# Value projections with the weights held and 272 tokens moving, followed by transposes

## The diff under test

The value columns are projected as the others are: 128 columns of weights held, 272 tokens moving, three jobs (va0, vb0, vb1) in place of four. ScalarE copies the result to `v_cols`; one projection later TensorE turns it in three fp32 transposes into a further bank (a job "vt"), and ScalarE copies that to the token rows of `v_all`.

```diff
--- before.py
+++ after.py
@@ -142,10 +142,10 @@
 LAG = 3
 
 WARM_STEPS, WARM_PRODUCTS = 4, 2
-PROJECTIONS = ["qa0", "qa1", "qa2", "qa3", "ka0", "va0", "va1", "qb0", "qb1", "kb0", "kb1", "vb0", "vb1", "uc0",
-               "uc1"]
-
-CHUNK_ENDS = ["qa1", "qa3", "va1", "qb1", "kb1", "vb1", "uc1"]
+PROJECTIONS = ["qa0", "qa1", "qa2", "qa3", "ka0", "va0", "qb0", "qb1", "kb0", "kb1", "vb0", "vb1", "uc0", "uc1"]
+
+CHUNK_ENDS = ["qa1", "qa3", "va0", "qb1", "kb1", "vb1", "uc1"]
+VALUES = ["va0", "vb0", "vb1"]
 
 
 def normed(name):
@@ -241,8 +241,8 @@
         for name in PROJECTIONS:
             add(("z", l, name))
             if waiting:
-                add(("st", l, waiting))
-            waiting = name if normed(name) else None
+                add(("st" if normed(waiting) else "vt", l, waiting))
+            waiting = name if normed(name) or name in VALUES else None
         add(("kd", l, 0))
         add(("kd", l, 1))
         if l == 0:
@@ -447,6 +447,8 @@
         v_all = part([P, 3, 2 * HD + B_HEADS * B_V])
         mix_lo = place("mix_lo", [P, KT, T], arena_base + arena_at[0], F32R)
         arena_at[0] += KT * T
+
+        v_cols = place("v_cols", [P, len(VALUES), T], arena_base + arena_at[0] - KT * T)
         square = part([P, 2, T])
         PADDED = N_META + T
         pool_u = part([P, 2, PADDED])
@@ -814,27 +816,13 @@
                 key = ("z", l, name)
                 kind, j = name[:2], int(name[2])
                 o = open_job(key)
-                if kind in ("va", "vb"):
-                    chunk = ("in", l, 2 if kind == "va" else 5)
-                    for tile, at in [(META, 0), (REAL0, 256)] if j == 0 else [(REAL1, 0)]:
-                        t0, t1 = TOKENS[tile]
-                        for k in range(KT):
-                            q, m = divmod(k, SLOTS)
-                            if m == 0:
-                                w_h, w_l = unit(chunk, q)
-                            dst = o[0:t1 - t0, at:at + CW]
-                            pe.matmul(dst, h_hi[0][:, k, t0:t1], w_h[:, m, :], start=k == 0, stop=False)
-                            pe.matmul(dst, h_hi[0][:, k, t0:t1], w_l[:, m, :], start=False, stop=False)
-                            ins = pe.matmul(dst, h_lo[:, k, t0:t1], w_h[:, m, :], start=False, stop=k == KT - 1)
-                            if j == 1 and k == SLOTS - 1:
-                                ins.then_inc(unit_read, 1)
+                chunk, at = {"qa": (j // 2, j % 2), "ka": (2, 0), "va": (2, 1), "qb": (3, j), "kb": (4, j),
+                             "vb": (5, j), "uc": (6, j)}[kind]
+                t0 = first_token(l) if kind[0] == "q" else 0
+                if name == "qa0":
+                    ins = first_products(o, ("in", l, 0), h_hi[0], h_lo, t0, 2 * l)
                 else:
-                    chunk, at = {"qa": (j // 2, j % 2), "ka": (2, 0), "qb": (3, j), "kb": (4, j), "uc": (6, j)}[kind]
-                    t0 = first_token(l) if kind[0] == "q" else 0
-                    if name == "qa0":
-                        ins = first_products(o, ("in", l, 0), h_hi[0], h_lo, t0, 2 * l)
-                    else:
-                        ins = products(o, ("in", l, chunk), at, 0, KT, h_hi[0], h_lo, t0, True, True)
+                    ins = products(o, ("in", l, chunk), at, 0, KT, h_hi[0], h_lo, t0, True, True)
                 close(ins, key)
 
             def head_square(l, name):
@@ -847,6 +835,16 @@
                 pe.wait_ge(head_squares, l * len(NORMED) + n + 1)
                 mean = const("mean64" if name[1] == "a" else "mean32")
                 close(pe.matmul(o[:, t0:T], mean, square[:, n % 2, t0:T], start=True, stop=True), key)
+
+            def transpose_values(l, name):
+
+                key = ("vt", l, name)
+                o = open_job(key)
+                drained(pe, ("z", l, name))
+                for kt in (META, REAL0, REAL1):
+                    t0 = TOKENS[kt][0]
+                    ins = pe.transpose(o[:, kt * P:(kt + 1) * P], v_cols[:, VALUES.index(name), t0:t0 + P], ident)
+                close(ins, key)
 
             def scores_of(l, u):
                 g, qt, h = u
@@ -921,9 +919,11 @@
                 waiting = None
                 for name in PROJECTIONS:
                     project(l, name)
-                    if waiting:
+                    if waiting and normed(waiting):
                         head_square(l, waiting)
-                    waiting = name if normed(name) else None
+                    elif waiting:
+                        transpose_values(l, waiting)
+                    waiting = name if normed(name) or name in VALUES else None
 
                 drained(pe, ("z", l, "ka0"))
                 for i in range(2):
@@ -941,8 +941,8 @@
                 drained(pe, ("z", l, "kb1"))
                 drained(pe, ("kd", l, 0))
                 drained(pe, ("kd", l, 1))
-                for name in ("va0", "va1", "vb0", "vb1"):
-                    drained(pe, ("z", l, name))
+                for name in VALUES:
+                    drained(pe, ("vt", l, name))
                 pe.wait_ge(zeros_set, l + 1)
                 def keep_warm(l):
 
@@ -1267,6 +1267,14 @@
                 drain(nc.scalar.activation(rstd[:, n % 2, t0:T], o[:, t0:T], ACT.Sqrt, bias=eps),
                       ("st", l, name))
 
+            def rows_of_values(l, name):
+                o = full(act, ("vt", l, name))
+                at = P * VALUES.index(name)
+                act.wait_ge(zeros_set, l + 1)
+                nc.scalar.copy(v_all[0:N_META, META, at:at + P], o[0:N_META, 0:P])
+                drain(nc.scalar.copy(v_all[:, REAL0:REAL1 + 1, at:at + P],
+                                     o[:, P:3 * P].rearrange("p (t n) -> p t n", t=2)), ("vt", l, name))
+
             for l in range(DEPTH):
                 norm(l, 0)
                 waiting = None
@@ -1280,22 +1288,15 @@
 
                             full(act, ("st", l, NORMED[n - 2]))
                         nc.scalar.activation(square[:, n % 2, t0:T], o[:, t0:T], ACT.Square).then_inc(head_squares, 1)
-                    elif name == "va0":
-                        act.wait_ge(zeros_set, l + 1)
-                        nc.scalar.copy(v_all[0:N_META, META, 0:128], o[0:N_META, 128:256])
-                        drain(nc.scalar.copy(v_all[:, REAL0, 0:128], o[:, 384:512]), key)
-                    elif name == "va1":
-                        drain(nc.scalar.copy(v_all[:, REAL1, 0:128], o[:, 128:256]), key)
-                    elif name == "vb0":
-                        nc.scalar.copy(v_all[0:N_META, META, 128:384], o[0:N_META, 0:256])
-                        drain(nc.scalar.copy(v_all[:, REAL0, 128:384], o[:, 256:512]), key)
-                    elif name == "vb1":
-                        drain(nc.scalar.copy(v_all[:, REAL1, 128:384], o[:, 0:256]), key)
+                    elif name in VALUES:
+                        drain(nc.scalar.copy(v_cols[:, VALUES.index(name), :], o[:, 0:T]), key)
                     else:
                         drain(nc.scalar.copy(pool_u[:, int(name[2]), N_META:PADDED], o[:, 0:T]), key)
-                    if waiting:
+                    if waiting and normed(waiting):
                         head_std(l, waiting)
-                    waiting = name if normed(name) else None
+                    elif waiting:
+                        rows_of_values(l, waiting)
+                    waiting = name if normed(name) or name in VALUES else None
                     if name == "vb1":
                         load_table(ACT.Exp)
                         if l == 0:
```

## The computation

```python
for l in range(DEPTH):                       # DEPTH = 2
    h = rmsnorm(h_res, g_mix[l])
    z = h @ w_in[l]                          # (272 x 1024) @ (1024 x 1792)
    qa, ka, va, qb, kb, vb, uc = jnp.split(z, splits, axis=-1)   # 512,128,128,256,256,256,256 columns
    qa, ka, qb, kb = ...                     # rmsnorm within each head, with gains
    o_a = sliding_window_attention(qa, ka, va, ...)   # p @ v per block of 128 queries
    o_b = diff_attention(qb, kb, vb, ...)
    o_c = multiscale_pool(uc, ...)
    h_res = h_res + concat(o_a, o_b, o_c) @ w_out[l]
    h_res = h_res + (dense swiglu if l == 0 else top-2-of-8 experts)(rmsnorm(h_res, g_ffn[l]))
```

## The kernel as it stood

| | before |
|---|---|
| median of the runs | 1565.35 us |
| the profiled execution, its own time | 1564.12 us |
| its span in the profile | 1562.4 us |
| PE busy | 1483.8 us (95%) |
| DVE busy | 1194.7 us (76%) |
| ACT busy | 1009.9 us (65%) |
| POOL busy | 63.8 us (4%) |

### Profiler output for the unedited kernel

One profiled execution on the slowest core, in us unless ns is written; L12 is line 12 of the kernel. 1 busy time (PEld: TensorE's weight loads), 2 busy tenths in 40 slices (PEclk: granted clock), 3 DMA queues, 4 the chain that ended last, 5 costly groups with the idle time before them and its releaser, 6 DMA issues.

```text
span 1562.4 us, 23535 instructions
## 1 busy us (share of the span) xinstructions
PE 1483.8 (95%) x8124; PEld 1277.8 (82%) x8124; DVE 1194.7 (76%) x1517; ACT 1009.9 (65%) x1339; POOL 63.8 (4%) x81
## 2 busy tenths in 40 slices
PE   6998899999898899999999999999999999999994
PEld 5987799999887778888888888888888888887883
DVE  5756455444767488989988989889988988898984
ACT  4345344433445367877777777878778778877782
POOL 0150000000122000000000000000000000000001
PEclk9998999999998999999999999999999999999997
DMA  9520255545321499999999999999999999999942
GB/s 310 170 63 1 81 167 185 174 160 179 109 82 55 154 352 373 365 344 372 370 339 377 371 332 381 370 330 381 375 333 383 358 367 354 364 377 336 367 163 95
DMA packets 209321, 422.56 MB, mean 270 GB/s; under 512 B 6688, under 2 KB 63192, under 8 KB 209256
## 3 DMA queue, kind: packets, MB, share of 16 engines
q1 hardware_dynamic: 206544, 412.18, 74.6%
q0 software_dynamic: 2160, 7.98, 1.4%
q10 hardware_dynamic: 552, 1.53, 0.3%
HBM read 416.41 MB, written 5.26 MB: 270 GB/s over the span
## 4 chain that ended last, share of the span: by engine, by line
PE 87%; DVE 6%; issue 3%; ACT 2%; DMA 1%; POOLq 0%; DVEq 0%; POOL 0%; SPq 0%; ACTq 0%
PE bank L1144 13%; PE bank L1142 13%; PE bank L1143 13%; PE bank L1169 6%; PE bank L1171 6%; PE bank L1170 6%; PE bank L755 5%; PE bank L754 5%; PE bank L753 5%; PE bank L1102 2%; PE bank L1154 1%; PE bank L900 1%; PE bank L976 1%; PE bank L979 1%; PE bank L978 1%
## 5 line engine op out<-in xcount | busy, mean ns | idle before, releaser
L1729 DVE TENSOR_TENSOR w_lo<-ring,w_hi 128x1024 fp32r<-128x1024 f32 x672 | 797.5, 1222 | 115.1 <-ACT w_hi L1407 102.5
L1407 ACT CAST w_hi<-ring 128x1024 fp32r<-128x1024 f32 x672 | 699.5, 1053 | 194.1 <-PE bank L1171 99.5
L1142 PE MATMUL bank<-w_hi,te_hi 128*128 128x512 f32 x896 | 353.4, 394 | 1.7 <-DVE arena L1776 1.7
L1144 PE MATMUL bank<-w_hi,te_lo 128*128 128x512 f32 x896 | 349.9, 391 | 0.0
L1143 PE MATMUL bank<-w_lo,te_hi 128*128 128x512 f32 x896 | 349.0, 390 | 0.0
L1500 DVE TENSOR_TENSOR t_lo<-ring,t_hi 128x1024 fp32r<-128x1024 f32 (+1 forms) x103 | 121.8, 1202 | 106.5 <-ACT t_hi L1235 106.4
L1144 PEld LDWEIGHTS bank<-w_hi,te_lo 128*128 128x128 f32 x896 | 168.2, 188 | 35.8
L1142 PEld LDWEIGHTS bank<-w_hi,te_hi 128*128 128x128 f32 x896 | 168.3, 188 | 35.6 <-issue 1.8
L1143 PEld LDWEIGHTS bank<-w_lo,te_hi 128*128 128x128 f32 x896 | 168.4, 188 | 34.2
L1169 PE MATMUL bank<-w_hi,hid_hi 128*128 128x512 f32 x448 | 179.2, 400 | 2.3 <-DVE hid_lo L1841 2.3
L1171 PE MATMUL bank<-w_hi,hid_lo 128*128 128x512 f32 x448 | 176.8, 395 | 0.0
(11 more groups left out here) (222 smaller groups left out, 1830.0 us busy)
## 6 DMA issues: line engine op xcount, KB each, us to landing
ring<-in_w_exp_gate SPq DMA_DIRECT2D x112, 1024.0 KB, 6.7
ring<-in_w_exp_up SPq DMA_DIRECT2D x112, 1024.0 KB, 7.0
ring<-in_w_exp_down SPq DMA_DIRECT2D x112, 1024.0 KB, 6.8
ring<-in_w_in SPq DMA_DIRECT2D x14, 1024.0 KB, 8.8
ring<-in_w_ffn_gate SPq DMA_DIRECT2D x11, 1024.0 KB, 5.3
ring<-in_w_ffn_up SPq DMA_DIRECT2D x11, 1024.0 KB, 5.3
ring<-in_w_out SPq DMA_DIRECT2D x8, 1024.0 KB, 5.9
ring<-in_w_ffn_down SPq DMA_DIRECT2D x8, 1024.0 KB, 5.2
```

The costliest lines, as they stand in the source:

```text
L1142: pe.matmul(o[:, :], te_hi[:, k, :], hi[:, cols], start=k == 0, stop=False)
L1144: ins = pe.matmul(o[:, :], te_lo[:, k, :], hi[:, cols], start=False, stop=k == KT - 1)
L1407: nc.scalar.copy(w_hi[:, n % SLOTS, :], unit_weights(n)).then_inc(unit_rounded, 1)
L1729: V.tensor_tensor(w_lo[:, n % SLOTS, :], unit_weights(n), w_hi[:, n % SLOTS, :].bitcast(F32), ALU.subtract).then_inc(unit_split, 1)
```

## Measured

The edit hardly moved the run time (-0.37%).

| | before | with the change |
|---|---|---|
| median | 1564.75 us (7 runs) | 1559.24 us (7 runs; 1558.83 to 1560.62) |
| ratio, 95% interval | | 0.9963 (0.9953 to 0.9972) |
| profiled execution, its own time | 1564.12 us | 1558.83 us |
| its span | 1562.4 us | 1557.1 us |
| PE busy | 1483.8 us | 1471.5 us |

What follows compares the result with a forecast made beforehand. TensorE, almost without a gap, bounds the input projections; 6.1 us a layer saved, less a 3.0 us wait for VectorE and small slips, leaves 2.7, or 5.4 over two layers: 1560.0 us, range 1556.0 to 1563.2.

Steps and rivals of the forecast that it cites:

- TensorE's gain: Input projections: value products 17.3 us a layer become 9.4, less 1.8 for turns, saving 6.1 us a layer, 12 in all.
- The turns: Nine added fp32 turns a layer on TensorE: three, with the change of type, estimated at 0.6 us, so 1.8 a layer.
- VectorE's chain: From the end of qb1, VectorE normalises qb0, qb1, kb0, kb1 and splits two chunks: 17.2 us after about 1.0.
- The wait at uc0 through the bank of kb1: uc0, not uc1, reuses kb1's bank and waits for its normalisation: 3.0 us, a little already at vb0 and vb1.
- TensorE's work from the end of qb1 to uc0: Four projections, four means and one turn were to take about 15.2 us.
- Everything behind moves as a whole: The attention behind the projections was to start earlier and move as a whole.
- small slips: Unitemised small losses in each layer, taking the saving from about 3 us to 2.7.
- The strongest way to slower: ScalarE round trip and fp32 turns stall TensorE over 2 us at each of six value jobs, besides VectorE's wait: 1568 us.

## Afterwards

### Why the prediction was right

The prediction was 1560.0 us (1556.0 to 1563.2), 5.4 us below the kernel before. Measured were 1559.24 us, 5.5 below. The main cause: the value projections take 6.9 us less of TensorE's time in layer 0, 5.1 of it for va and 1.8 for vb, and 3.5 us of that is given back in new waits for VectorE. 2.9 of these lie at uc0 (the first projection behind the values), since the turn jobs push it onto the PSUM bank of kb1, where it waits until VectorE has normalised kb1. With the turns in banks outside that rotation the wait at uc0 is gone and the kernel takes 1553.91 us (ratio 0.9930, against 0.9963 with the change as it is). The mechanism was forecast, and the near hit of the number is in part luck: the two stretches of projections gain 6.5 us together, more than the 5.4 forecast, and 1.2 us of it is lost elsewhere.

- **TensorE's gain: 6.1 us a layer was forecast.** Measured in layer 0: 6.9. The va part is 15.36 - 10.24 = 5.12 us. The vb part is 1.8 us: the 3.5 us of new waits, measured below, less the 1.68 us by which the stretch behind qb1 grew. The 0.8 us over the forecast are the turns, as the next point shows. The sum counts all 144 products alike, which is right for the total and hides the split: va had moved 256 columns to use 128 of them, so that part removes 48 products of 72, and vb only 24 of 72. With va alone changed the kernel takes 1555.78 us, less than with the whole change (ratios 0.9948 and 0.9963; their intervals overlap, the trace's stretches are clear, 9.95 us gained against 6.5).
- **The turns: put at 0.6 us for three.** Mis-sized: this is where the forecast gain was short. From 52.73 (the last product ahead of the turns) to 53.31 (the second behind them) are 0.58 us, where two product distances without turns are 0.25: three turns cost 0.33 us with the change of type, and 17.3 - 9.4 - 3 x 0.33 gives the 6.9. The mean matmul over 272 columns, from which the estimate came, costs 0.46 by the same reading. The profile records 0.27 us for one turn and 0.49 us from the start of the first to the end of the third, so they overlap, and a duration is not to be multiplied. The Trainium skill, in "TensorE: Matmul & The Clock Gate", "Part 4: PE-mode transpose", gives about 275 ns for one bf16 turn in a kernel; the 0.27 us of these fp32 turns agrees.
- **VectorE's chain: 1.0 + 17.2 = 18.2 us from the end of qb1.** Measured 56.18 to 74.47, 18.3 us. Right: it is made of durations that the change does not touch, and from its first reciprocal at 57.36 it runs without a gap.
- **The wait at uc0 through the bank of kb1: 3.0 us, a little of it at vb0 and vb1.** Right in place, short by 0.5 us. The idle times recorded are 2.62 at uc0, 0.68 at vb0 and 0.19 at vb1 in layer 0; they are counted from the end of the product before, and the delay is longer. From the turn job ahead of uc0 to the second product of uc0 are 3.34 us (71.42 to 74.76), and 0.46 where nothing waits (77.64 to 78.10): 2.9 us. By the same reading vb0 is 0.94 us late and vb1 0.46, 4.3 us in all; vb0 of the kernel before was already 0.8 late, so 3.5 are new. The forecast took 15.2 us for TensorE's work from the end of qb1 to uc0. A projection with its mean takes 3.45 us (56.18 to 59.63), so four of them and one turn at 0.6 give 14.4; 15.2 comes out only with the wait at vb0 that the kernel before has already, which the prediction does not say. Moving only the turn jobs to other banks took 5.3 us off the time with VectorE's work unchanged.
- **Everything behind moves as a whole.** This step missed. The two projection stretches are 3.4 and 3.1 us shorter, 6.5 in all, but the profiled spans differ by 5.3. The difference arises ahead of everything the change touches: the first product of the projections starts at 24.34 us where before it started at 23.41, and the mean matmul behind ka0 at 45.94 where before it was 44.47, 1.5 us later. Part of that is the granted clock, which averages 0.60 from 26 to 34 us with the change and 0.74 before. All four kernels of the experiments are late at that mark too, by 0.8 to 2.3 us. Whether the change brings this about or it varies from run to run, one trace of each kernel does not show. All the rest of the kernel together is 0.3 us shorter. The forecast of 2.7 us a layer allowed "small slips" and undersized the gain (by 0.8 us) and the waits (by 0.5 us) alike, and so landed on the total for reasons that it had not named.
- **The strongest way to slower** (stalls over 2 us at each of six value jobs, 1568 us) is not how it went: no turn job waited, and the value jobs waited 0.7 us at most, for VectorE. A slower kernel exists by another way: with only vb changed it takes 1571.82 us. There the 2.6 us wait at uc0 is followed in both layers by a granted clock of 0.5 for some 3.4 us, and uc0 takes 4.64 us in place of 3.11. With the turns of that kernel in other banks it takes 1562.55 us. The prediction had no term for slower products behind a wait.

Open: after a wait of the same length the clock fell in both layers with vb alone changed and in neither with the whole change. The waits ahead of it are alike (0.68 and 0.19 us against 0.64 and 0.23 in layer 0), and the granted clock is 1.00 before it in both. What decided it stays open. The Trainium skill ("TensorE: Matmul & The Clock Gate", Part 1, "What's actually happening") says that the check behind the clock runs free of the kernel, so that the moment of a transition varies from run to run; with one trace of each kernel no run here shows whether that is the reason. Also, with vb alone changed some 0.7 us of the loss are not accounted for; in its traced execution the mean matmul behind ka0 starts 2.3 us later than before.

### What to carry to other kernels

A job added to a rotation of buffers moves every later job to another predecessor: write down, for the new order, whose buffer each job inherits and when that one comes free; here this was worth 5.3 us, as much as the whole change. Split a change by where its parts lie against the other engines' chains: the part ahead of VectorE's busy stretch kept its gain (8.7 us by itself), the part inside it lost. And when a wait of a few microseconds is added to TensorE, allow for the slower products that may follow it.

### What the runs showed of the hardware that was not expected

- A wait of 2.61 us that began with TensorE at its full clock was followed about 0.6 us later by a fall to half the clock lasting some 3.4 us (uc0's 24 products: 4.64 us against 3.11), in two of the four places with such a wait. The Trainium skill, in "TensorE: Matmul & The Clock Gate", "HAM oscillation — how this bites in real kernels", describes longer waits, of some 3 to 5 us, after which the next group of matmuls runs slow every time; here a shorter wait did it in one kernel and not in the other.
- Holding 16 columns of weights in place of 128 hardly quickens a product: 256 columns moved follow each other at 0.113 us with 16 held (45.05 to 47.54) and at 0.118 us with 128 held (47.65 to 50.37). The projection of the 16 meta tokens thus cost about as much as that of 128 tokens: of the 72 products a layer that the change removes, 48 are those of the meta tokens.
